# Hybrid trunk kernel, one core: the fifth weight slot's rounding, the memory heads' root and the last top-8 rounds in another order

## The chip, the cores and the metric

The kernel runs on one core of a Trainium2 chip. The metric is the device time of one execution in microseconds, as the median of several runs. The kernel before takes 1940.16 us (median of 3 runs, 1937.23 to 1944.58).

## The reference, cut to what matters

Two layers work on x (512 tokens by 1024, float32). Each layer is a SwiGLU block (FFN1), a mix of three groups of heads, and a second SwiGLU block (FFN2):

```python
for l in range(DEPTH):                                     # DEPTH = 2
    x = x + 0.5 * swiglu(rms_norm(x, ffn1_norm[l]), ...)   # D_FF = 2816
    z = rms_norm(x, mix_norm[l]) @ w_in[l]
    aq, ak, av, iq, ik, iw, pu, mq = split(z)
    y_attn = dsa_attention(...)   # 8 heads x 64; each query keeps its 128 best keys by an index score
    y_pool = multiscale_pool(pu, ...)
    y_mem = memory_attention(mq, rms_norm(mem) @ w_mem_kv[l], ...)  # 4 heads, 256 memory tokens
    x = x + concatenate([y_attn, y_pool, y_mem]) @ w_out[l]
    x = x + 0.5 * swiglu(rms_norm(x, ffn2_norm[l]), ...)
```

In the memory attention, keys and queries are normalised per head (a root mean square over 64 values, `mk` and `mq`). The 128 best keys of a query are found in 16 rounds: each takes the 8 largest values of a score row and overwrites them.

## The kernel before, in words

**Weights.** All weights come as a stream of 326 slots of 128x1024 float32, in a ring of 4 buffers. A slot passes through four hands: SyncE loads it from memory (`raw`, L373, after the low part of the slot 4 places before has landed); ScalarE rounds it (`w_hi`, L987) and writes its negative (`w_lo`, L988); GpSimd issues a DMA that adds `raw` to that negative (L418), so `w_lo` becomes the low part; TensorE multiplies. Every product is three matmuls (high by high, high by low, low by high). `round_ahead(l, n)` (L980) is ScalarE's step: it waits until slot n is used up and slot n+4 is loaded, and rounds slot n+4. The first three slots of the kernel are rounded by ScalarE, VectorE and GpSimd directly.

**FFN.** Each slot of gate or up weights gives one 128x512 bank of PSUM. VectorE multiplies the bank by the inverse root `r` (L1241 gate, L1244 up; the latter frees the pair of banks, `gu_free`), ScalarE applies Silu (L1004) and rounds the product (L1007), VectorE makes its low part (L1248, L1250). `r` comes from the sum of squares (TensorE, `token_sums`), a root on ScalarE (`root`, L977) and a reciprocal on VectorE (L1216). In the first FFN of the kernel `token_sums` stands between slots 2 and 3. ScalarE's order there is: `prepare` (the rounding of x, squares, and slot 3), `root`, then the loop over pairs of chunks, each of which begins with a `round_ahead`: slot 4 before the first Silu, slot 5 after it.

**Mix.** TensorE's order is written out by hand (L668 to L799): index queries and keys, values, `aq` and `ak` with the top-8 rounds on VectorE beside them, the memory's keys and values (`project_kv`), `mq`, the spread of the keys' inverse roots over the rows (L783), the first five of eight steps of the first `pu` slot (`pool_slot`), the sums of squares of the `mq` heads (`heads_sum(2)`, L654, into bank 6), the other three steps, the transposes of the memory keys (L795, into bank 4), and the transposes of the `mq` root (`root_columns(2)`, L664). Then two waits (L818, L819), and the attention: 48 units in pairs, `logits(n)` for units n and n+1, into banks 0, 1 and 4.

ScalarE in the same stretch: `kv` out of PSUM (L1105), the root of the memory keys (L1108), squares of `mq`, the rounding of the scaled keys and of `mq` (`split_hi`, L1075, six in this stretch), `zmk_hi` (the memory keys out of bank 4, L1122, which waits for the transposes), `head_root(2)` (the `mq` root out of bank 6, L1080), then the exponentials.

VectorE: low part of the keys' inverse root (L1368), the squares and sums of the memory keys (L1374, L1376, after `kv`), `evacuate_z(8)` and the normalised memory keys (L1383), `evacuate_z(9)` (`mq`, L1264), four products of the keys with their spread inverse root (L1393, out of banks 4 to 7, `zn_ready`), two top-8 rounds (L1324, L1327), the mask from the scores (L1399), the low part of the memory keys (L1402, out of bank 4, `mk_lo_ready`), and the first `pu` chunk out of bank 2 (L1264, counted in `proj_ready`).

Of the kernel before, what the change touches and what calls it, by code (L numbers as in the profile page):

```python
# [38 lines left out]
FC = FF // P  # L39
# [7 lines left out]
MIX_BASE = {}  # L47
# [62 lines left out]
def build(nc, x_t, mem_t, weights, pool_w, params, consts, out):  # L110
# [8 lines left out]
    def place(name, cols, at, dt=f32, parts=P):  # L119
        return nc.alloc_sbuf_tensor_at(name, [parts, cols], dt, offset=at)  # L120
# [3 lines left out]
    def new(name, cols, dt=f32, parts=P):  # L124
        at = cursor[0]
        cursor[0] += -(-cols * 4 // 64) * 64
        return place(name, cols, at, dt, parts)
# [12 lines left out]
    r = new("r", T)  # L140
# [16 lines left out]
    u = place("u", 2 * T, a_hi_at + 4 * tile_b)  # L157
# [46 lines left out]
    bank = [nc.alloc_psum_tensor(f"bank{i}", [P, 512], f32) for i in range(8)]  # L204
    logit_bank = [bank[0], bank[1], bank[4]]

    def chunk(t, j, n=T, size=None):
        return t[:, j * n:j * n + (size or n)]
# [4 lines left out]
    def sem(name):  # L213
        return nc.alloc_semaphore(name)
# [48 lines left out]
    mk_lo_ready = sem("mk_lo_ready")  # L263
# [103 lines left out]
    with nc.Block() as block:  # L367
# [130 lines left out]
        def _(pe):  # L498
# [7 lines left out]
            def mm(out_, lhsT, rhs, start=True, stop=True):  # L506
                return nc.tensor.matmul(out_, lhsT, rhs, start=start, stop=stop, skip_group_check=True)  # L507
# [131 lines left out]
            def mix(l):  # L639
# [176 lines left out]


                pe.wait_ge(proj_ready, (l + 1) * PROJ - 1)  # L818
                pe.wait_ge(mk_lo_ready, l + 1)  # L819

                def pool_part(ks):

# [28 lines left out]
                def logits(n):  # L851

                    i, h, is_mem, blocks = unit(n)
                    if n >= 2:
                        pe.wait_ge(lm_ready, l * UNITS + (n - 1))
                    j = h // 2
                    if i == TT - 1:

                        pe.wait_ge(zlo_ready, l * ZT + ((2 * QT if is_mem else QT) + j + 1))
                    if is_mem:  # L860
                        keys = slice(j * MEM, (j + 1) * MEM)
                        (qh, ql), (kh, kl) = (zmq_hi[j], zmq_lo[j]), (zmk_hi[:, keys], zmk_lo[:, keys])
                    else:
                        (qh, ql), (kh, kl) = (zq_hi[j], zq_lo[j]), (zk_hi[j], zk_lo[j])
                    for part, (zq, zk) in enumerate(((qh, kh), (qh, kl), (ql, kh))):
                        for half in range(2):
                            p = slice(half * HD, (half + 1) * HD)
                            last = mm(logit_bank[(n + half) % 3][:, 0:blocks * P],
                                      zq[p, i * P:(i + 1) * P], zk[p, 0:blocks * P],
                                      part == 0, part == 2)  # L870
                            if part == 2:
                                last.then_inc(logit_done[half], 1)
# [88 lines left out]
        def _(act):  # L961
            def prepare(l, ph, gain, last_slot):

                for j in range(DC):
                    act.wait_ge(x_new, (l * 3 + ph) * DC + (j + 1))
                    nc.scalar.activation(chunk(h_hi, j), chunk(x, j), ACT.Copy,  # L966
                                         scale=par[:, ds(l * PARAMS + (gain + j), 1)])\
                        .then_inc(hi_ready, 1)
                for half in range(2):
                    s = slice(half * 4 * T, (half + 1) * 4 * T)  # L970
                    nc.scalar.activation(sq[:, s], x[:, s], ACT.Square).then_inc(sq_ready, 1)
                round_ahead(l, last_slot)

            def root(l, ph):
                act.wait_ge(consts_loaded, 16)
                act.wait_ge(sum_done, l * 3 + (ph + 1))
                nc.scalar.activation(r[:, :], bank[4][:, :], ACT.Sqrt, bias=con(C_EPS),  # L977
                                     scale=1.0 / D).then_inc(rms_ready, 1)

            def round_ahead(l, n, off=0):  # L980

                pos = place_of(l, n + RING)
                s = slice(pos * SLOT, (pos + 1) * SLOT)

                act.wait_ge(slot_done, off + (l * SLOTS + n + RING + 1))
                act.wait_ge(w_loaded[pos], off * (16 // RING) + 16 * ((l * SLOTS + n + RING) // RING + 1))
                nc.scalar.activation(w_hi[:, s], raw[:, s], ACT.Copy).then_inc(w_hi_done, 1)  # L987
                nc.scalar.activation(w_lo[:, s], raw[:, s], ACT.Copy, scale=-1.0)\  # L988
                    .then_inc(w_neg_done, 1)

            def ffn(l, e):
                at = FFN_BASE[e]
                prepare(l, 2 * e, (G_FFN1, G_FFN2)[e], at - 1)
                root(l, 2 * e)
                nc.scalar.preload_act_table(ACT.Silu)

                with act.Fori(0, FC // 2) as i:
                    f = i * 2
                    for half in range(2):
                        done = (l * 2 + e) * FC + f + (half + 1)  # L1000
                        g = chunk(t1, half)
                        round_ahead(l, at + 2 * half, f * 2)
                        act.wait_ge(gate_ready, done)
                        nc.scalar.activation(g, g, ACT.Silu).then_inc(silu_ready, 1)  # L1004
                        round_ahead(l, at + 2 * half + 1, f * 2)
                        act.wait_ge(prod_ready, done)
                        nc.scalar.activation(a_hi[:, ds(f * T + half * T, T)], chunk(t2, half),  # L1007
                                             ACT.Copy).then_inc(a_hi_ready, 1)

                down = at + 2 * FC  # L1010
                rounds = (FC - RING) // RING
                with act.Fori(0, rounds) as i:
                    for off in range(RING):
                        round_ahead(l, down + off, i * RING)

                for n in range(rounds * RING, FC - RING if l == LAYERS - 1 and e == 1 else FC - 1):
                    round_ahead(l, down + n)

            def mix(l):
# [23 lines left out]
                n = 0  # L1043
# [33 lines left out]
                def head_root(g):  # L1077

                    act.wait_ge(zsum_done, l * ROOT_GROUPS + (g + 1))
                    nc.scalar.activation(hrms[g][:, :], bank[6][:, :], ACT.Sqrt, bias=con(C_EPS),  # L1080
                                         scale=1.0 / HD).then_inc(hrms_ready, 1)
# [30 lines left out]
                for j in range(QT, 2 * QT):  # L1112
# [4 lines left out]
                split_hi(2 * QT + 1)  # L1117


                act.wait_ge(mkt_done, l + 1)  # L1120
                act.wait_ge(gain_ready, l + 1)
                nc.scalar.activation(zmk_hi, bank[4][:, :], ACT.Copy,  # L1122
                                     scale=gain_qk[:, 1:2]).then_inc(mk_hi_ready, 1)
                head_root(2)

                def pool_hi(i):

# [61 lines left out]
        def _(dve):  # L1189
# [65 lines left out]
            def mix(l):  # L1255
# [5 lines left out]
                def evacuate(j, slot, out_, in_, rr):  # L1261

                    dve.wait_ge(slot_done, l * SLOTS + (RING + slot + 1))
                    V.tensor_tensor(out=out_, in0=in_, in1=rr, op=ALU.mult).then_inc(proj_ready, 1)  # L1264
# [30 lines left out]
                n = 0  # L1295
# [39 lines left out]
                def rounds(n):  # L1335
                    for _ in range(n):
                        take_largest(l * DVE_CHAIN + links[0])
                        links[0] += ROUND_CHAIN

                def evacuate_z(j):  # L1340
                    name, i = ("aq", "ak", "mq")[j // QT], j % QT
                    evacuate(4 + j, MIX_BASE[name] + i, chunk(z, j), bank[j % 4][:, :], r[:, :])
# [26 lines left out]
                                op=ALU.subtract).then_inc(hr_lo_ready, 1)  # L1369


                dve.wait_ge(kv_ready, (l + 1) * MT)
                keys = kv[:, :].rearrange("p (i c) -> p i c", c=T)[:, :, 0:MEM]
                link(l, V.tensor_tensor(out=mk_sq[:, :].rearrange("p (i c) -> p i c", c=MEM),  # L1374
# [6 lines left out]
                for i in range(MT):  # L1381
# [3 lines left out]
                        in0=kv[:, i * T:i * T + MEM].rearrange("p (h d) -> p h d", d=HD),  # L1385
                        in1=mk_rms[:, s].unsqueeze(2).broadcast_to([P, MEM_HEADS, HD]), op=ALU.mult)
                last.then_inc(mk_n_ready, 1)
                evacuate_z(2 * QT + 1)
                dve.wait_ge(gain_ready, l + 1)
                for s in range(QT):  # L1390
# [1 line left out]
                    t = chunk(z, QT + s)  # L1392
                    V.scalar_tensor_tensor(out=t, in0=t, scalar=gain_qk[:, 0:1], in1=bank[4 + s][:, :],  # L1393
                                           op0=ALU.mult, op1=ALU.mult).then_inc(zn_ready, 1)
                rounds(2)


                dve.wait_ge(dve_chain, l * DVE_CHAIN + links[0])
                V.tensor_scalar(score[:, :], score[:, :], TAKEN, NEG, ALU.not_equal,  # L1399
                                ALU.mult).then_inc(bias_ready, 1)  # L1400
                dve.wait_ge(mk_hi_ready, l + 1)
                V.scalar_tensor_tensor(out=zmk_lo, in0=bank[4][:, :], scalar=gain_qk[:, 1:2],  # L1402
                                       in1=zmk_hi.bitcast(f32), op0=ALU.mult,
                                       op1=ALU.subtract).then_inc(mk_lo_ready, 1)
                evacuate(14, MIX_BASE["pu"], chunk(u, 0), bank[2][:, :], r[:, :])
                dve.wait_ge(bias_ready, l + 1)
                dve.wait_ge(rq_ready, l * 2 + 1)

# [183 lines left out]
```

## Time and profile before

| | |
|---|---|
| median of 3 runs | 1940.16 us (1937.23 to 1944.58) |
| profiled execution, its own time | 1940.32 us |
| its span | 1938.5 us |
| TensorE busy | 1909.4 us, 99% of the span |
| ScalarE / VectorE / GpSimd busy | 958.4 / 617.4 / 347.9 us |
| mean granted TensorE clock | 0.996 |

The time is 1.8 us longer than the span. Busy shares are means over stages with different limits. A wait is shown with the engine, line and tile that ended it. The granted clock of a stretch is 1.00 at the upper of TensorE's two levels (2.4 GHz) and 0.50 at the lower (1.2 GHz).

### The profile page before, as it was taken

How to read it: one execution, taken by the hardware profiler on the slowest of the kernel's cores; microseconds unless marked ns; L12 is line 12 of the kernel's file. 1: busy time of each engine (PE TensorE's matmuls, PEld its weight loads, DVE VectorE, ACT ScalarE, POOL GpSimd, SP SyncE). 2: the span in 40 equal slices, each digit the busy share in tenths (PEclk: the TensorE clock that was granted, in tenths of full speed). 3: DMA queues.
4: the chain of work that ended last, by engine and by line, in shares of the span. 5: the costliest groups of instructions: out<-in, count | busy, mean ns of one | idle time of the engine just before them, and what ended most of it. 6: DMA issues, size and time to landing. Idle time of an engine off the chain costs nothing.

```text
span 1938.5 us, 25996 instructions
## 1 busy us (share of the span) xinstructions
PE 1909.4 (99%) x9100; PEld 1550.9 (80%) x9100; DVE 617.4 (32%) x1181; ACT 958.4 (49%) x1294; POOL 347.9 (18%) x397
## 2 busy tenths in 40 slices
PE   7999999999999999999999999999999999999999
PEld 5888888877668888888888888888876688888887
DVE  5222210268663322220052222004776442222101
ACT  5444443565665544443364444336656564444432
POOL 1111111112421111111111111111216011111110
PEclk9999999999999999999999999999999999999999
DMA  6888888778336888888878888888780379888885
GB/s 200 209 189 193 194 196 195 184 186 193 81 88 163 203 193 192 193 193 196 192 183 206 189 191 190 193 195 199 179 209 19 87 184 224 189 200 187 192 195 141
DMA packets 96105, 348.15 MB, mean 180 GB/s; under 512 B 10800, under 2 KB 11056, under 8 KB 95792
## 3 DMA queue, kind: packets, MB, share of 16 engines
q0 software_dynamic: 46512, 169.37, 49.4%
q1 hardware_dynamic: 48960, 175.67, 27.8%
q10 hardware_dynamic: 576, 2.36, 0.3%
q8 instruction: 36, 0.59, 0.1%
q14 instruction: 21, 0.17, 0.0%
HBM read 175.91 MB, written 2.10 MB: 92 GB/s over the span
## 4 chain that ended last, share of the span: by engine, by line
PE 96%; DVE 1%; issue 1%; ACT 1%; DMA 1%; SPq 0%; DVEq 0%; ACTq 0%; POOLq 0%
PE bank L507 95%; PE bank L880 1%; DMA x<-x_t 0%; DVE x L1226 0%; DMA w_lo<-raw 0%; DVE z L1393 0%; DVE pt L358 0%; DVE score L1327 0%; DVE t L1430 0%; DVE top L1324 0%; ACT prob L1142 0%; DVE score L1399 0%; ACT w_hi L987 0%; ACT a_hi L1158 0%; ACT t L1142 0%
## 5 line engine op out<-in xcount | busy, mean ns | idle before, releaser
L987 ACT ACTIVATE w_hi<-raw 128x1024 fp32r<-128x1024 f32 x323 | 342.1, 1059 | 838.3 <-PE bank L507 805.7
L507 PE MATMUL bank<-h_hi,w_hi 128*128 128x512 f32 x1648 | 649.6, 394 | 13.9 <-ACT h_hi L966 8.8
L507 PE MATMUL bank<-h_hi,w_lo 128*128 128x512 f32 x1648 | 644.6, 391 | 0.0
L507 PE MATMUL bank<-h_lo,w_hi 128*128 128x512 f32 x1648 | 628.5, 390 | 0.0
L418 POOL DMA_DIRECT2D w_lo<-raw x323 | 278.3, 867 | 1508.0 <-ACT w_lo L988 1471.1
L507 PEld LDWEIGHTS bank<-h_hi,w_hi 128*128 128x128 f32 x1648 | 311.3, 189 | 87.2 <-issue 15.3
L507 PEld LDWEIGHTS bank<-h_hi,w_lo 128*128 128x128 f32 x1648 | 311.3, 189 | 65.2
L507 PEld LDWEIGHTS bank<-h_lo,w_hi 128*128 128x128 f32 x1648 | 310.4, 188 | 65.8 <-issue 1.4
L988 ACT ACTIVATE w_lo<-raw 128x1024 fp32r<-128x1024 f32 x323 | 336.6, 1042 | 0.0
L507 PE MATMUL bank<-a_hi,w_hi 128*128 (+1 forms) x832 | 324.6, 390 | 0.0
L507 PE MATMUL bank<-a_lo,w_hi 128*128 (+1 forms) x832 | 323.8, 389 | 0.0
L507 PE MATMUL bank<-a_hi,w_lo 128*128 (+1 forms) x832 | 323.7, 389 | 0.0
L1226 DVE SCALAR_TENSOR_TENSOR x<-bank,x 128x512 f32<-128x512 f32 x48 | 32.7, 691 | 513.2 <-PE bank L507 513.2
L507 PEld LDWEIGHTS bank<-a_hi,w_hi 128*128 128x128 f32 x832 | 156.2, 188 | 33.8 <-issue 1.4
L507 PEld LDWEIGHTS bank<-a_lo,w_hi 128*128 128x128 f32 x832 | 156.2, 188 | 32.3
L507 PEld LDWEIGHTS bank<-a_hi,w_lo 128*128 128x128 f32 x832 | 156.2, 188 | 32.2
L1244 DVE TENSOR_TENSOR t<-bank,r 128x512 f32<-128x512 f32 x88 | 60.8, 691 | 379.9 <-PE bank L507 379.9
L1241 DVE TENSOR_TENSOR t<-bank,r 128x512 f32<-128x512 f32 x88 | 60.8, 691 | 160.2 <-PE bank L507 160.2
L1250 DVE TENSOR_TENSOR a_lo<-t,a_hi 128x512 f32 x88 | 60.9, 692 | 114.4 <-ACT a_hi L1007 114.4
L1248 DVE TENSOR_TENSOR t<-t,t 128x512 f32<-128x512 f32 x88 | 60.9, 692 | 11.7 <-ACT t L1004 1.4
L1004 ACT ACTIVATE t<-t 128x512 f32<-128x512 f32 x88 | 54.0, 614 | 4.5 <-DVE t L1241 4.5
L1007 ACT ACTIVATE a_hi<-t 128x512 f32 x88 | 54.0, 613 | 0.0
(149 smaller groups left out, 1135.3 us busy)
## 6 DMA issues: line engine op xcount, KB each, us to landing
raw<-weights SPq DMA_DIRECT2D x326, 512.0 KB, 4.6
w_lo<-raw POOLq DMA_DIRECT2D x323, 512.0 KB, 5.9
x<-x_t SPq DMA_DIRECT2D x4, 512.0 KB, 7.7
mem<-mem_t ACTq DMA_DIRECT2D x2, 1024.0 KB, 7.0
out_t<-x SPq DMA_DIRECT2D x8, 256.0 KB, 2.1
const<-consts SPq DMA_DIRECT2D x1, 481.5 KB, 10.2
wpool<-pool_w ACTq DMA_DIRECT2D x2, 128.0 KB, 7.0
par<-params SPq DMA_DIRECT2D x1, 38.0 KB, 3.1
```

Source lines behind the costliest of these rows:

```text
L418: G.dma_start(w_lo[:, s], raw[:, s], accum_op=ALU.add).then_inc(w_ready[pos], 16)
L507: return nc.tensor.matmul(out_, lhsT, rhs, start=start, stop=stop, skip_group_check=True)
L880: last = nc.tensor.transpose(bank[2 + n % 2][:, b * P:(b + 1) * P], prob[n % 4][:, b * P:(b + 1) * P], con(C_ID, P))
L987: nc.scalar.activation(w_hi[:, s], raw[:, s], ACT.Copy).then_inc(w_hi_done, 1)
L988: nc.scalar.activation(w_lo[:, s], raw[:, s], ACT.Copy, scale=-1.0)\
L1004: nc.scalar.activation(g, g, ACT.Silu).then_inc(silu_ready, 1)
L1007: nc.scalar.activation(a_hi[:, ds(f * T + half * T, T)], chunk(t2, half), ACT.Copy).then_inc(a_hi_ready, 1)
L1226: V.scalar_tensor_tensor(out=chunk(x, j), in0=bank[j][:, :], scalar=scale, in1=chunk(x, j), op0=ALU.mult, op1=ALU.add)\
L1241: V.tensor_tensor(out=g, in0=bank[2 * half][:, :], in1=r[:, :], op=ALU.mult).then_inc(gate_ready, 1)
L1244: V.tensor_tensor(out=h, in0=bank[2 * half + 1][:, :], in1=r[:, :], op=ALU.mult).then_inc(gu_free, 1)
L1248: V.tensor_tensor(out=h, in0=g, in1=h, op=ALU.mult).then_inc(prod_ready, 1)
L1250: V.tensor_tensor(out=a_lo[:, ds(f * T + half * T, T)], in0=h, in1=a_hi[:, ds(f * T + half * T, T)].bitcast(f32), op=ALU.subtract).then_in ...
```

## The change

On ScalarE, the first FFN of the kernel rounds slot 4 ahead of `root`, and the loop's first pair of chunks is written out before the loop without that `round_ahead`. In the mix, `head_root(2)` goes ahead of `zmk_hi` on ScalarE. On VectorE, one of the last two top-8 rounds goes ahead of the memory keys' squares, the other ahead of `evacuate_z(9)`; the first `pu` chunk goes ahead of the low part of the memory keys. On TensorE, the wait for that low part moves from the front of the attention to the second pair of logits.

```diff
@@ TensorE, mix
                 pe.wait_ge(proj_ready, (l + 1) * PROJ - 1)
-                pe.wait_ge(mk_lo_ready, l + 1)
...
                     if n >= 2:
                         pe.wait_ge(lm_ready, l * UNITS + (n - 1))
+                    if n == 2:
+                        pe.wait_ge(mk_lo_ready, l + 1)
@@ ScalarE, ffn
                 prepare(l, 2 * e, (G_FFN1, G_FFN2)[e], at - 1)
+                ahead = l == 0 and e == 0
+                if ahead:
+                    round_ahead(l, at)
                 root(l, 2 * e)
                 nc.scalar.preload_act_table(ACT.Silu)
...
-                with act.Fori(0, FC // 2) as i:
-                    f = i * 2
+                def two_chunks(f, rounded=False):
                     for half in range(2):
...
-                        round_ahead(l, at + 2 * half, f * 2)
+                        if not (rounded and half == 0):
+                            round_ahead(l, at + 2 * half, f * 2)
...
+                if ahead:
+                    two_chunks(0, True)
+                with act.Fori(1 if ahead else 0, FC // 2) as i:
+                    two_chunks(i * 2)
@@ ScalarE, mix
+                head_root(2)
                 act.wait_ge(mkt_done, l + 1)
                 act.wait_ge(gain_ready, l + 1)
                 nc.scalar.activation(zmk_hi, bank[4][:, :], ACT.Copy,
                                      scale=gain_qk[:, 1:2]).then_inc(mk_hi_ready, 1)
-                head_root(2)
@@ VectorE, mix
+                rounds(1)
                 dve.wait_ge(kv_ready, (l + 1) * MT)
...
                 last.then_inc(mk_n_ready, 1)
+                rounds(1)
                 evacuate_z(2 * QT + 1)
...
-                rounds(2)
...
+                evacuate(14, MIX_BASE["pu"], chunk(u, 0), bank[2][:, :], r[:, :])
                 dve.wait_ge(mk_hi_ready, l + 1)
                 V.scalar_tensor_tensor(out=zmk_lo, ...).then_inc(mk_lo_ready, 1)
-                evacuate(14, MIX_BASE["pu"], chunk(u, 0), bank[2][:, :], r[:, :])
```

## Rows read from the trace of the kernel before

**Rows 1.** The page: busy time, share of the span and instructions of each engine.
```profile
PE 1909.4 (99%) x9100; PEld 1550.9 (80%) x9100; DVE 617.4 (32%) x1181; ACT 958.4 (49%) x1294; POOL 347.9 (18%) x397
```

**Rows 2.** TensorE's waits in the whole span: us in total, times, longest.
```profile
PE bank L507 <- DMA w_lo<-raw: 5.1, 1, 5.1
PE bank L880 <- DVE pt L358: 4.9, 9, 0.8
PE bank L507 <- DVE u L1264: 3.3, 2, 1.7
PE bank L664 <- ACT hrms_mq L1080: 2.7, 2, 1.4
```

**Rows 3.** Timeline of TensorE at the start; start, length, idle before and releaser.
```profile
39.84 0.79 PE L507 MATMUL bank<-h_hi,w_hi 128*128 128x512 f32 x1 [5.08 <-DMA w_lo<-raw]
...
48.09 0.39 PE L507 MATMUL bank<-h_hi,w_hi 128*128 128x512 f32 x1
```

**Rows 4.** Timeline of TensorE before the attention of layer 0.
```profile
503.44 0.60 PE L795 MATMUL bank<-const,mk_n 128*128 128x128 f32 x4
505.40 0.66 PE L664 MATMUL bank<-const,hrms_mq 128*128 128x128 f32 x4 [1.36 <-ACT hrms_mq L1080]
```

**Rows 5.** Stretches: us; busy PE, PEld, DVE, ACT, POOL; granted clock; DMA share; GB/s.
```profile
18.00:19.00 1.00, 1.00 (x6) 0.84 (x5) 1.00 (x1) 1.00 (x2) 0.66 (x1) 1.00 0.09 37
22.80:28.25 5.45, 5.45 (x26) 4.51 (x25) 1.88 (x2) 0.00 (x0) 0.00 (x0) 1.00 0.62 156
39.84:48.40 8.56, 8.56 (x26) 6.80 (x27) 2.50 (x5) 3.81 (x6) 1.72 (x2) 0.67 1.00 210
1463.20:1469.00 5.80, 5.80 (x17) 3.72 (x17) 1.43 (x4) 1.52 (x4) 0.00 (x0) 0.51 0.00 0
```

**Rows 6.** Chain that ended last: the first 40 matmuls of the attention, layers 0 and 1.
```profile
507.72 8.86 PE bank L507 x40
...
1463.20 11.44 PE bank L507 x40
```

**Rows 7.** Timelines of ScalarE, VectorE and GpSimd at the start.
```profile
29.35 1.28 ACT L977 ACT_TABLE_LOAD   x1 [9.57 <-PE bank L507]
...
35.65 0.68 DVE L1244 TENSOR_TENSOR t<-bank,r 128x512 f32<-128x512 f32 x1
...
38.86 0.86 POOL L418 DMA_DIRECT2D w_lo<-raw  x1 [2.76 <-ACT w_lo L988]
```

**Rows 8.** Landing of the low-part DMAs that GpSimd issued at 20.40 and at 38.86.
```profile
DMA to landing us min/median/max: 4.7/4.7/4.7
...
DMA to landing us min/median/max: 5.5/5.5/5.5
```

**Rows 9.** Timelines of VectorE, ScalarE and TensorE before the attention of layer 1.
```profile
1450.00 0.76 DVE L1383 TENSOR_TENSOR mk_n<-kv,mk_rms 128x256 f32<-128x256 f32 x2
1451.53 0.69 DVE L1264 TENSOR_TENSOR z<-bank,r 128x512 f32<-128x512 f32 x1 [0.77 <-PE bank L507]
1452.26 2.72 DVE L1393 SCALAR_TENSOR_TENSOR z<-z,gain_qk,bank 128x512 f32<-128x512 f32 x4
...
1453.04 3.65 ACT L1075 ACTIVATE a_hi<-z 128x512 fp32r<-128x512 f32 x6 [0.15 <-DVE z L1393]
...
1455.73 1.07 PE L507 MATMUL bank<-t,const 128*32 128x512 f32 x8
...
1458.91 0.60 PE L795 MATMUL bank<-const,mk_n 128*128 128x128 f32 x4
```

**Rows 10.** Timeline of VectorE before the attention of layer 0.
```profile
490.45 0.69 DVE L1374 TENSOR_TENSOR mk_sq<-kv 128x512 f32<-128x512 f32 x1 [2.50 <-ACT kv L1105]
...
496.06 0.69 DVE L1264 TENSOR_TENSOR z<-bank,r 128x512 f32<-128x512 f32 x1 [2.69 <-PE bank L507]
...
499.42 1.47 DVE L1324 MAX8 top<-score 128x8 f32<-128x512 f32 x3
...
502.38 1.47 DVE L1324 MAX8 top<-score 128x8 f32<-128x512 f32 x3
```

More of the change, by code:

```diff
@@ L993, in ffn @@
                 prepare(l, 2 * e, (G_FFN1, G_FFN2)[e], at - 1)
+                ahead = l == 0 and e == 0
+                if ahead:
+                    round_ahead(l, at)
                 root(l, 2 * e)
                 nc.scalar.preload_act_table(ACT.Silu)
-                with act.Fori(0, FC // 2) as i:
-                    f = i * 2
+                def two_chunks(f, rounded=False):
                     for half in range(2):
-                        done = (l * 2 + e) * FC + f + (half + 1)
+                        done = f + ((l * 2 + e) * FC + half + 1)
                         g = chunk(t1, half)
-                        round_ahead(l, at + 2 * half, f * 2)
+                        if not (rounded and half == 0):
+                            round_ahead(l, at + 2 * half, f * 2)
                         act.wait_ge(gate_ready, done)
```

## The prediction

> **What bounds the kernel now.** I read the page first: TensorE is busy for 99% of the span [rows 1], so nothing that another engine does more quickly counts unless TensorE stands still for it. The next view is therefore TensorE's waits [rows 2]. Three of its groups are the ones that the edits touch: one wait of 5.1 us for a low part of a weight slot, two waits (3.3 us together) for the first `pu` chunk, and two (2.7 us) for the `mq` root. Together that is 11.1 us. The nine waits for `pt` (4.9 us) lie inside the attention and are touched by no edit. The timelines then say where each wait lies: the long one at 34.76 to 39.84 [rows 3], the others just before the attention of either layer [rows 4]. The last view is the granted clock over stretches [rows 5]. After the long stop it is 0.67 on average, so part of that stretch ran at the lower level (1.2 GHz), and in layer 1 the stretch after the two stops shows 0.51, nearly all at the lower level. What the engine did before both falls was to stand still. That is a second price of the waits, and the chain shows its size: the same 40 matmuls took 8.86 us in layer 0 and 11.44 in layer 1 [rows 6].
>
> **Edit 1, slot 4 ahead of the first root.** Two ScalarE instructions move. Now they follow the root and both table loads; the GpSimd DMA behind them lands at 39.8, where TensorE resumes [rows 3]. In the new place they need slot 0 used up and slot 4 loaded. ScalarE is idle for 9.57 us up to 29.35 [rows 7], that is from 19.8; the DMA share has fallen to 0.09 at 18 to 19 us [rows 5], so I take the early loads, slot 4 among them, as landed by then. Slot 0's last matmul ends near 21 by TensorE's timeline (16 matmuls with `h_lo` end at 22.9, of which the first 8 are slot 0's). So rounding takes ScalarE from about 21 to 23, the DMA can be issued by 24 and lands 4.7 to 5.5 us later [rows 8], before 30. The root at 29.35 is not delayed: 6 us of idle time cover it. If that cover were gone, root, reciprocal and all of what follows would be late one for one. SyncE's queue gains too: its load of slot 8 waits for this landing and moves forward by some 10 us.
>
> The wait does not vanish, since two others stand behind it. TensorE's slot 4 writes the banks of slots 0 and 1, freed by VectorE's L1244, which ends at 36.33 [rows 7] and hangs on the root, not on slot 4. So TensorE starts slot 4 at 36.4. One slot takes 5.45 us at the upper clock [rows 5]: it is through at 41.9. Slot 5 is rounded after the first Silu, which waits for the same VectorE work, so its DMA is issued at 38.86 as now [rows 7]. It lands 4.7 to 5.5 us later [rows 8], at 43.6 to 44.4. I take 43.6: the later landing had the load of slot 8 beside it, and this load is now gone from there. TensorE begins slot 5 at 43.6 instead of 48.09 [rows 3]: **4.5 us** gained (3.7 at the other end). In it is the fall of the clock: slot 4 took 48.09 - 39.84 = 8.25 us instead of 5.45, so a fall costs 2.8. Whether the two new stops (1.7 and 1.7 us) make it fall too is not in this trace; layer 0 has stops of 1.36 and 1.67 us [rows 2, 4] without slow matmuls behind them, layer 1 has the same ones with a fall. I take none, with 2.8 for one as the other bound.
>
> **Edit 2, the `mq` root ahead of the memory keys.** In layer 0 TensorE waits 1.36 us for the root and runs the root's transposes at 505.40 [rows 4]. `heads_sum(2)` precedes the last three steps of the `pu` slot, so ScalarE can take the root while TensorE still multiplies; the six roundings ahead of it take 3.65 us in a row [rows 9]. Then the root's transposes follow those of the memory keys at 504.04 + 0.66 = 504.70 [rows 4].
>
> **Edits 3 and 4, rounds and `pu` chunk.** One round takes 502.38 - 499.42 = 2.96 us [rows 10]. Two of them stand between the scaled keys and the `pu` chunk now, and the chunk comes when they, the mask and the memory keys' low part are through. In the new order VectorE has the mask done by about 501 and waits for the `pu` slot itself, whose last matmul ends as the L795 row begins, 503.4 to 503.6; with 0.7 for the chunk it is ready at 504.3, before 504.70. So logits start at 504.7 instead of 507.72 [rows 6]: **3.0 us** in layer 0. The first round lies in an idle stretch of 2.50 us and the second in one of 2.69 [rows 10]; they overhang by some 0.3 each, so `evacuate_z(9)` comes 0.6 late; behind it are queued the four products, and TensorE's `heads_sum(2)` needs the third (it overwrites the bank that this product reads). It has 1.4 us to spare (layer 1's rows show the same distance: the third product is done by 1452.26 + 3 x 0.68 = 1454.3, the sums start at 1455.73 [rows 9]), so the overhang costs nothing in layer 0. The wait for the memory keys' low part now stands before the second pair of logits. ScalarE takes the keys at 504.1 to 504.8, VectorE the low part by 505.6; the second pair comes 3 us after the first, at 507.8. It is covered by 2 us; beyond that TensorE's whole queue would wait one for one.
>
> **Layer 1** has less room. The second round starts when the normalised keys end (1450.00 + 0.76 [rows 9]) and lasts 2.96, to 1453.65, where `evacuate_z(9)` stood at 1451.53: 2.1 late. The third product moves from 1454.3 to 1456.4, and `heads_sum(2)`, now at 1455.73, waits 0.8 us. ScalarE's roundings come 2.1 later too, and the root behind them is done near 1459.7; TensorE, 0.8 late, has the memory keys' transposes from 1459.7 to 1460.3, so the root still suffices. Its transposes end at 1460.95 and logits start there instead of 1463.20 [rows 6]: **2.25 us**. With one stop of 0.8 us in place of two of 1.36 and 1.68, I take it that the clock no longer falls: 11.44 - 8.86 = **2.6 us** [rows 6], with nothing as the other bound.
>
> **Sum.** 4.5 + 3.0 + 2.25 + 2.6 = 12.3 us. Behind the four places TensorE runs on without waits that hang on an absolute time, so the gain carries to the end. The profiled execution took 1940.3 us (span 1938.5), which is the median of the runs within 0.2: 1940.3 - 12.3 = **1928.0 us**. A difference of 0.5%, 9.7 us, is about what a measurement of this kernel can tell from no change; the forecast is 0.63%.
>
> **Rivals.**
> - *The clock falls again in the stops that remain.* For it: layers 0 and 1 had the same stops and only one of them fell. Against it: each new stop is shorter than the pairs of stops now. One fall in slot 5 or in a layer costs 2.6 to 2.8: 1930.7. In slot 4 it costs less, since 36.4 + 8.25 = 44.65 is only 1.05 past 43.6: 1929.1. Two: 1933.4. The Trainium skill (TensorE: Matmul & The Clock Gate, "What's actually happening") says that the monitor behind the clock runs freely, so the same kernel shows different numbers of slow matmuls from run to run; by that rule a fall is partly chance, which the two layers here bear out.
> - *VectorE's moved rounds take the place of the wait.* For it: the second round overhangs by 2.1 us in layer 1, whose memory keys came late behind a weight load, and that may fall otherwise in another execution. Then `heads_sum(2)` waits in both layers and the two layers' 5.25 us go: 1933.3.
> - *The change does not do what it says at the start.* If slot 4's load lands only near 29, its rounding is no earlier than the root and nothing of the 4.5 us comes: 1932.5. Against it is the DMA share of 0.09.
> - *Slower.* ScalarE's queue is in order: the root now stands behind a wait for slot 4's load and slot 0's end. Held until t, the root is late by t + 2 - 29.35, and with it the reciprocal, the freed banks and every slot. From a hold of about 40 us on, the 12.3 us are lost and the kernel is slower than before. Nothing in the rows holds ScalarE that long.
>
> **How the numbers follow.** Forecast 0.62, clock 0.18, rounds 0.12, start without effect 0.05, slower 0.03. The range has the forecast with the spread of runs (the lowest run shown lies 2.9 us under its median): 1925.0; upward it takes in one or two falls and the rounds: 1933.5. Under 1930.5 (faster by over 0.5%) lie nearly all of the forecast and under half of the clock case: 0.66. Within 0.5% lies the rest but the last rival: 0.31. Slower: 0.03.
>
> **What would show it.** TensorE's waits: the 5.1 us wait gone, in its place two of about 1.7 us, ended by VectorE's L1244 near 36.4 and by the low part of slot 5 near 43.6; the rows for `u` and `hrms_mq` gone; in layer 1 a wait of 0.8 us before `heads_sum(2)`. The first 40 matmuls of the attention in 8.9 us in both layers. Wrong would be a granted clock near 0.5 after 36 us or after the heads' sums, a root later than 29.35, or logits that start later than 1 us after the last transposes.

## The result and the profile after

The changed kernel takes 1927.17 us (median of 4 runs, 1925.39 to 1927.92) against 1941.09 us before (4 runs). The ratio is 0.9928, with a 95% interval of 0.9914 to 0.9942, so the change is 0.7% faster. The profiled execution took 1927.92 us with a span of 1926.1, 12.4 us under the span before.

TensorE's waits of the changed kernel (us in total, times, longest; to be read against [rows 2]; left out in both are the wait for the first rounded `x`, 8.8 us before and 9.0 now, and entries of 0.6 us and less):

```profile
PE bank L881 <- DVE pt L358: 5.1, 10, 0.8
PE bank L507 <- DVE t L1253: 1.7, 1, 1.7
PE bank L507 <- DMA w_lo<-raw: 1.6, 3, 1.2
```

The waits for the first `pu` chunk and for the `mq` root are gone. The 5.1 us wait at the start is gone too, and two shorter ones stand in its place. The timelines of TensorE, ScalarE and GpSimd at the start show them (L1253 is L1244 of the kernel before):

```profile
36.70 0.49 PE L507 MATMUL bank<-h_hi,w_hi 128*128 128x512 f32 x1 [1.72 <-DVE t L1253]
43.66 0.50 PE L507 MATMUL bank<-h_hi,w_hi 128*128 128x512 f32 x1 [1.21 <-DMA w_lo<-raw]
...
29.58 1.28 ACT L978 ACT_TABLE_LOAD   x1 [6.21 <-PE bank L507]
...
23.97 0.86 POOL L418 DMA_DIRECT2D w_lo<-raw  x1 [2.37 <-ACT w_lo L989]
39.10 0.86 POOL L418 DMA_DIRECT2D w_lo<-raw  x1 [14.27 <-ACT w_lo L989]
```

Slot 4's DMA is issued at 23.97 instead of 35.24, and ScalarE still has 6.21 us idle ahead of the root. Slot 5's DMA is issued at 39.10, 0.24 us later than before, and it is now the last to arrive. The granted clock over the stretches with both stops (columns as in [rows 5]) stays at the upper level:

```profile
34.70:38.74 4.04, 2.33 (x11) 1.70 (x10) 2.23 (x4) 2.74 (x4) 0.00 (x0) 1.00 0.00 0
36.70:43.60 6.90, 5.75 (x24) 4.42 (x24) 3.26 (x5) 6.90 (x9) 1.72 (x2) 1.00 0.46 85
```

Before the attention of layer 1, TensorE's timeline has no idle mark left (sums of squares, transposes of the keys, transposes of the root, first logits), and VectorE waits for TensorE:

```profile
1449.16 1.06 PE L507 MATMUL bank<-t,const 128*32 128x512 f32 x8
1452.35 0.60 PE L795 MATMUL bank<-const,mk_n 128*128 128x128 f32 x4
1452.78 0.60 PE L664 MATMUL bank<-const,hrms_mq 128*128 128x128 f32 x4
1453.31 0.74 PE L507 MATMUL bank<-a_hi 64*128 64x512 f32 x4
...
1445.08 0.68 DVE L1273 TENSOR_TENSOR z<-bank,r 128x512 f32<-128x512 f32 x1
1452.54 0.69 DVE L1273 TENSOR_TENSOR u<-bank,r 128x512 f32<-128x512 f32 x1 [3.43 <-PE bank L507]
```

VectorE's second round follows its work on the memory keys, and ScalarE takes these out of PSUM behind a rounding that waits for a weight load. These are ScalarE's waits for that load, first in layers 0 and 1 of the kernel before, then in layers 0 and 1 of the changed one:

```profile
487.26 1.06 ACT L987 ACTIVATE w_hi<-raw 128x1024 fp32r<-128x1024 f32 x1 [2.14 <-DMA raw<-weights]
1444.66 1.06 ACT L987 ACTIVATE w_hi<-raw 128x1024 fp32r<-128x1024 f32 x1 [4.11 <-DMA raw<-weights]
...
484.70 1.06 ACT L988 ACTIVATE w_hi<-raw 128x1024 fp32r<-128x1024 f32 x1 [3.82 <-DMA raw<-weights]
1435.29 1.06 ACT L988 ACTIVATE w_hi<-raw 128x1024 fp32r<-128x1024 f32 x1 [1.72 <-DMA raw<-weights]
```

The late layer of the changed kernel is therefore layer 0. There the four products of the keys and TensorE's sums of squares run like this:

```profile
493.69 0.68 DVE L1273 TENSOR_TENSOR z<-bank,r 128x512 f32<-128x512 f32 x1
494.28 2.71 DVE L1404 SCALAR_TENSOR_TENSOR z<-z,gain_qk,bank 128x512 f32<-128x512 f32 x4
...
496.49 1.06 PE L507 MATMUL bank<-t,const 128*32 128x512 f32 x8
```

The third product ends near 496.3 (an estimate: 494.28 and three quarters of 2.71), 0.2 us ahead of the sums that need it. In the runs below that stop there, the distance is 0.2 us too, so layer 0 had no slack left.

The first matmuls of the attention stand in the chain that ended last as one unbroken piece in either layer, at the upper clock in both (against 8.86 and 11.44 [rows 6]):

```profile
500.69 8.84 PE bank L507 x41
...
1453.38 8.84 PE bank L507 x41
```

Places that both traces have give the account:

| place | before | after | gain so far |
|---|---|---|---|
| TensorE begins slot 5 | 48.09 | 43.66 | 4.4 |
| keys' transposes, layer 0 | 503.44 | 499.66 | 3.8 |
| first logits, layer 0 | 507.72 | 500.62 | 7.1 |
| keys' transposes, layer 1 | 1458.91 | 1452.35 | 6.6 |
| first logits, layer 1 | 1463.20 | 1453.31 | 9.9 |
| end of span | 1938.5 | 1926.1 | 12.4 |

So each preparation of the attention gave 3.3 us and the clock in layer 1 gave 2.5. On the way to the keys' transposes 0.65 us went back in layer 0 and 0.54 in layer 1. The trace marks a low part of a weight slot that landed late in each of them (start to start 0.55 and 0.62 us, where 0.23 is usual), which is 0.3 and 0.4 us of it:

```profile
477.77 0.39 PE L507 MATMUL bank<-w_hi,a_lo 128*128 128x512 f32 x1
478.32 0.50 PE L507 MATMUL bank<-w_hi,a_hi 128*128 128x512 f32 x1 [0.16 <-DMA w_lo<-raw]
...
1438.62 0.39 PE L507 MATMUL bank<-h_hi,w_lo 128*128 128x512 f32 x1
1439.24 0.47 PE L507 MATMUL bank<-h_hi,w_hi 128*128 128x512 f32 x1 [0.24 <-DMA w_lo<-raw]
```

### The profile page after: what moved, and what is told of

Read it like the earlier page. It is cut to its first block, busy times and chain, and to the rows that moved or that the text cites. A ratio compares the mean times of both kernels' runs of the same rounds, so it can differ in the third digit from the quotient of the medians.

```text
span 1926.1 us, 25986 instructions
## 1 busy us (share of the span) xinstructions
PE 1904.4 (99%) x9100; PEld 1546.9 (80%) x9100; DVE 616.9 (32%) x1181; ACT 958.7 (50%) x1294; POOL 349.2 (18%) x397
## 4 chain that ended last, share of the span: by engine, by line
PE 95%; DVE 2%; DMA 2%; ACT 1%; issue 1%; SPq 0%; DVEq 0%; ACTq 0%; POOLq 0%
PE bank L507 93%; PE bank L881 1%; DMA w_lo<-raw 1%; DVE h_lo L1212 0%; DMA raw<-weights 0%; DVE x L1235 0%; DVE t L1440 0%; DVE pt L358 0%; DVE r L1225 0%; ACT w_lo L989 0%; ACT prob L1151 0%; ACT w_hi L988 0%; ACT t L1151 0%; ACT a_hi L1167 0%; PE bank L664 0%
## 5 line engine op out<-in xcount | busy, mean ns | idle before, releaser
L1253 DVE TENSOR_TENSOR t<-bank,r 128x512 f32<-128x512 f32 x88 | 60.8, 691 | 379.2 <-PE bank L507 379.2
L1011 ACT ACTIVATE a_hi<-t 128x512 f32 (+1 forms) x88 | 54.0, 614 | 0.0
```

The lines of the kernel that those rows point to most:

```text
L1253: V.tensor_tensor(out=h, in0=bank[2 * half + 1][:, :], in1=r[:, :], op=ALU.mult).then_inc(gu_free, 1)
```

## The experiments

The theory is the prediction's: at each place only the wait that ends last counts, and taking it away uncovers the next. The rival named with each run says otherwise. The kernels were timed in four sittings, each beside the kernel before; ratios are to that. The kernel before had medians of 1939.37 to 1941.60 us in them, so the traces carry the verdicts on single microseconds. Each trace is of one execution.

**Edit 1 alone** (the mix as before):

```diff
+                ahead = l == 0 and e == 0
+                if ahead:
+                    round_ahead(l, at)
                 root(l, 2 * e)
...
-                        round_ahead(l, at + 2 * half, f * 2)
+                        if not (rounded and half == 0):
+                            round_ahead(l, at + 2 * half, f * 2)
```

> Edit 1 alone. Theory (in each place only the wait that ends last counts, and removing it uncovers the next): TensorE begins slot 5 near 43.7 us instead of 48.1, so 4.4 us less, about 1936.7; before both attentions the two stops of 1.4 and 1.7 us stay, and the clock may fall there (2.6 us each). Rival (the start's wait is only moved, the gain comes from the layers): within 2 us of the kernel before, 1939 to 1941.

Measured: 1937.46 us, ratio 0.9987 (0.9978 to 0.9996). TensorE began slot 5 at 43.24, after stops of 1.72 and 1.20 us, with the clock at its upper level. That is 4.85 us before 48.09, of which 0.3 is an earlier first matmul, so the theory's place and size hold in the trace. The span is only 3.1 us shorter, since in this execution the clock fell in layer 0 as well (the 40 matmuls took 10.42 us instead of 8.86). The trace speaks against the rival: the first stage gives its 4.4 us by itself. The time alone would not, since the interval of the ratio is 0.8 to 4.3 us.

**Edits 2 to 4 alone** (the changed kernel with edit 1 taken back):

> Edits 2 to 4 without edit 1. Theory: logits start 0.9 us after the memory keys' transposes begin instead of 4.3, so 3.4 us per layer, 6.8 together, and 2.6 more for each fall of the clock that no longer happens: 1930 to 1934; the 5.1 us wait and the slow matmuls behind it stay. Rival (VectorE's moved rounds stop TensorE at the heads' sums): 3.0 us or less in all, 1938 to 1941.

Measured: 1931.46 us, ratio 0.9956 (0.9942 to 0.9970). The wait of 5.08 us at the start stayed, followed by a stretch of 5 us at a granted clock of 0.50. Logits began 0.97 us after the start of the keys' transposes in both layers, with no fall of the clock. The theory holds; no stop at the heads' sums appeared here.

**Edit 2 alone:**

```diff
+                head_root(2)
                 act.wait_ge(mkt_done, l + 1)
...
-                head_root(2)
```

> Edit 2 alone on the kernel before. Theory: the wait for the memory queries' root goes, but the first pool chunk is no earlier, so its wait grows from 1.7 to 3.0 us and logits start where they did: no change (within 0.3 us in the trace; about 1941). Rival (waits add up): 1.36 us per layer, 2.7 together, 1938.4.

Measured: 1941.99 us, ratio 1.0006 (0.9996 to 1.0015). TensorE's waits:

```profile
PE bank L507 <- DVE u L1264: 6.5, 2, 3.3
```

The two waits for the root are gone and the two waits for `pu` have grown from 3.3 to 6.5 us together, to the same end: logits began 4.29 us after the start of the keys' transposes in layer 0, 4.28 before. The waits do not add up; the theory holds.

**The changed kernel without edit 2:**

```diff
-                head_root(2)
                 act.wait_ge(mkt_done, l + 1)
...
+                head_root(2)
```

> The changed kernel without edit 2. Theory: one stop of 1.4 us before the transposes of the root comes back in each layer, nothing behind it, since the pool chunk is ready: 2.7 us slower than the changed kernel, 1929.9, and a stop this short leaves the clock at its upper level. Rival (edit 2 was only worth something with the rounds still in their old place): no difference, 1927.2.

Measured: 1931.25 us, ratio 0.9956 (0.9942 to 0.9969). The root's stop came back with 1.35 us in each layer (2.7 together), so edit 2 is worth that once the rounds are out of the way. But layer 1 of this execution shows a second wait, on the scaled keys, with slow matmuls behind it. Timelines of TensorE, ScalarE and VectorE, and the clock:

```profile
1453.09 1.52 PE L507 MATMUL bank<-t,const 128*32 128x512 f32 x8 [1.98 <-DVE z L1404]
1454.54 0.80 PE L507 MATMUL bank<-h_hi,w_hi 128*128 128x512 f32 x1
...
1441.30 1.06 ACT L988 ACTIVATE w_hi<-raw 128x1024 fp32r<-128x1024 f32 x1 [6.14 <-DMA raw<-weights]
1444.49 0.69 DVE L1384 TENSOR_TENSOR mk_sq<-kv 128x512 f32<-128x512 f32 x1 [3.53 <-ACT kv L1114]
...
1455.00:1457.00 2.00, 2.00 (x6) 1.52 (x6) 0.00 (x0) 0.30 (x1) 2.00 (x3) 0.51 0.00 0
```

ScalarE waited 6.14 us for a weight load, the memory keys left PSUM behind that rounding, VectorE's squares, second round and scaled keys all came late, and TensorE's sums waited 1.98 us. This is the wait that the prediction put at 0.8 us for layer 1; it depends on how late the load is and is not in every execution.

**The two rounds back in their old place, the rest changed:**

```diff
-                rounds(1)
                 dve.wait_ge(kv_ready, (l + 1) * MT)
...
-                rounds(1)
                 evacuate_z(2 * QT + 1)
...
+                rounds(2)
```

> The changed kernel with the last two top-8 rounds back behind the scaled keys. Theory: the pool chunk comes when rounds (6.0 us) and mask (0.9) are through, some 2.3 us after the root's transposes end, so one stop of 2.3 us per layer: 4.6 us slower than the changed kernel, 1931.8; with a fall of the clock 2.6 more for each. Rival (the new order of pool chunk and low part is enough): under 1 us slower, 1928.

Measured: 1934.73 us, ratio 0.9975 (0.9964 to 0.9986):

```profile
PE bank L507 <- DVE u L1273: 5.2, 2, 2.6
```

One stop of 2.6 us per layer, and in layer 1 the clock fell behind it. Of the mix's edits, the rounds are the one whose loss costs most; the rival is out.

**The `pu` chunk back behind the low part of the memory keys:**

```diff
-                evacuate(14, MIX_BASE["pu"], chunk(u, 0), bank[2][:, :], r[:, :])
                 dve.wait_ge(mk_hi_ready, l + 1)
                 V.scalar_tensor_tensor(out=zmk_lo, ...).then_inc(mk_lo_ready, 1)
+                evacuate(14, MIX_BASE["pu"], chunk(u, 0), bank[2][:, :], r[:, :])
```

> The changed kernel with the pool chunk again behind the low part of the memory keys on VectorE. Theory: the low part waits for ScalarE's high part, which follows the transposes by 0.7 us, so the pool chunk is ready 1.5 us after the root's transposes end: 1.5 us per layer, 3.0 slower than the changed kernel, 1930.2. Rival (with the rounds gone VectorE has time for both): no difference, 1927.2.

Measured: 1931.51 us, ratio 0.9961 (0.9947 to 0.9976):

```profile
PE bank L507 <- DVE u L1273: 3.5, 2, 1.7
PE bank L507 <- DVE z L1404: 1.4, 2, 0.8
```

The stop is 1.7 us per layer instead of the expected 1.5: this edit, too, is needed beside the others. No run puts TensorE's wait for the low part of the memory keys back in front of the attention. In layer 0 of the changed kernel that low part ended at 501.77 and the first logits began at 500.62, so an estimate from these two is 1.2 us per layer; it is not tested. In both layers of this execution the scaled keys were late by 0.84 and 0.55 us (ScalarE had waited 4.24 and 3.94 us for the weight load).

**Slot 5 ahead of the first root as well** (a step beyond the change):

```diff
                     round_ahead(l, at)
+                    round_ahead(l, at + 1)
...
-                        round_ahead(l, at + 2 * half + 1, f * 2)
+                        if not (rounded and half == 0):
+                            round_ahead(l, at + 2 * half + 1, f * 2)
```

> The changed kernel with slot 5 rounded ahead of the first root as well (ScalarE has 6.2 us idle there, the rounding takes 2.0). Theory: the 1.2 us wait for slot 5's low part goes and nothing takes its place, since slots 6 and 7 come 2 us earlier too: 1.2 us faster than the changed kernel, 1926.0; root at 29.6 us as before. Rival (the next slot's low part or VectorE's banks wait instead): no difference in the trace's end, 1927.2.

Measured: 1925.30 us, ratio 0.9931 (0.9915 to 0.9947). At the start the trace has only the stop of 1.72 us for VectorE's banks, which ends at 35.78; none for slot 5, 6 or 7. ScalarE kept 4.27 us idle ahead of the root. The theory holds in the trace; against the changed kernel the time alone does not tell.

**The first sum of squares in the middle of slot 2, on top of that:**

```diff
-                        if up and between:
-                            between(l, ph)
...
                         for k in range(DC):
+                            if not up and k == DC // 2 and between:
+                                between(l, ph)
```

> As the run with slot 5 ahead, and the first sum of squares on TensorE stands in the middle of slot 2 instead of behind it, 2.7 us earlier. Theory: the root, the reciprocal and the freed banks come 2.7 us earlier, before slot 3 ends, so the 1.7 us wait for VectorE goes too: 2.9 us faster than the changed kernel, 1924.3. Rival (the sum of squares itself is not ready, and TensorE waits in the middle of slot 2): no gain or a new wait ended by VectorE's sums, 1926 to 1928.

Measured: 1923.59 us, ratio 0.9919 (0.9904 to 0.9934). TensorE took the sums at 24.98 without a wait, the root began at 26.09, and from the first matmul on TensorE's waits have no entry of the start left:

```profile
PE bank L507 <- ACT h_hi L967: 8.3, 1, 8.3
PE bank L881 <- DVE pt L358: 5.0, 9, 0.8
PE bank L507 <- issue: 1.0, 3, 0.4
```

The rival's wait for VectorE's sums did not come. The span, 1922.3 us, is 3.8 below the changed kernel's, of which 2.9 are the two stops; TensorE also began its first matmul 0.7 us earlier in that execution.

**Both rounds ahead of the second `mq` chunk** (doubles what may be late):

```diff
-                rounds(1)
                 dve.wait_ge(kv_ready, (l + 1) * MT)
...
-                rounds(1)
+                rounds(2)
                 evacuate_z(2 * QT + 1)
```

> The changed kernel with both moved rounds between the normalised memory keys and the second memory-query chunk (doubles what stands ahead of that chunk). Theory: the scaled keys come 2 to 3 us later, and TensorE's sums of squares of the memory queries stand still for the third of them: 2.8 us in layer 0, 0.7 to 1.6 us in layer 1, so 3 to 4.5 us slower than the changed kernel, 1930 to 1932, and a fall of the clock (2.6) where a stop is near 3 us. Rival (VectorE has slack for both there): no such wait, 1927.2.

Measured: 1932.86 us, ratio 0.9950 (0.9933 to 0.9966):

```profile
PE bank L507 <- DVE z L1403: 4.6, 2, 2.9
...
1454.12 1.94 PE L507 MATMUL bank<-t,const 128*32 128x512 f32 x8 [2.91 <-DVE z L1403]
```

The stop at the heads' sums is made at will: 1.64 us in layer 0 and 2.91 in layer 1. Behind the longer one the clock fell: the granted clock was 0.50 from 1454 to 1456, and the eight sums took 1.94 us instead of 1.06. The sum of the stops is as expected, but the layers are the other way round: ScalarE had waited 2.12 us for the weight load in layer 0 and 4.01 in layer 1. The load, not the layer, goes with the size of the stop.

**The second round behind the scaled keys, with the early sums:**

```diff
-                rounds(1)
                 evacuate_z(2 * QT + 1)
...
                                            op0=ALU.mult, op1=ALU.mult).then_inc(zn_ready, 1)
+                rounds(1)
```

> As the run with the early sums, and the second round stands behind the scaled keys, in VectorE's 2.2 to 3.4 us idle ahead of the pool chunk. Theory: the scaled keys are no longer late whatever the weight load does, no wait of TensorE on them remains, and the pool chunk is just in time (round 3.0 and mask 0.8 end 0.2 us before the slot does): same as the run with the early sums where that had no such wait, 1923.6, logits 1.0 us after the start of the keys' transposes. Rival (the round makes the pool chunk late): logits 0.5 us or more later in each layer, 1924.6 or more.

Measured: 1923.17 us, ratio 0.9904 (0.9887 to 0.9920). ScalarE waited 3.95 and 4.20 us for the weight load in this execution, as long as in the runs that stopped, and no wait on the scaled keys appeared. The third product ended 1.4 us ahead of the sums in either layer (by the same estimate as above), against 0.2 in layer 0 of the changed kernel. A load as late as the one of 6.14 us was not seen with this order. Logits came 1.16 us after the keys' transposes instead of 0.97, since the mask behind the round took 1.45 us instead of 0.77 (last section). That is 0.2 us per layer, in the rival's direction but less than its 0.5.

**Memory keys out of PSUM ahead of the rounding, with the early sums:**

```diff
-                round_ahead(l, MIX_BASE["kv"] + 3)
+                act.wait_ge(slot_done, l * SLOTS + MIX_BASE["kv"] + 3 + RING + 1)
                 act.wait_ge(rmem_ready, l + 1)
...
+                round_ahead(l, MIX_BASE["kv"] + 3)
```

> As the run with the early sums, and ScalarE takes the memory keys and values out of PSUM ahead of the rounding that waits for a weight load. Theory: the keys' squares on VectorE no longer start behind that load (1.7 to 6.1 us of waiting in the runs so far), so both rounds end earlier; in an execution without a late load nothing changes: 1923.6, and VectorE's idle time ahead of the pool chunk grows by 1 to 3 us. Rival (ScalarE's root of the memory keys, now behind the rounding, is as late as before): the normalised keys come no earlier, same idle time as before.

Measured: 1923.44 us, ratio 0.9909 (0.9893 to 0.9926). The keys left PSUM 18.3 us before their transposes in both layers (13.1 to 15.2 in the changed kernel), no wait on the scaled keys appeared, and VectorE's idle time ahead of `pu` is 3.00 and 2.98 us. The expected growth by 1 to 3 us did not come: 2.18 and 3.43 in the changed kernel, 3.35 and 3.36 in the run with the early sums. In the latter and here the keys' squares follow the first round with no idle time, so VectorE's own queue holds them. The weight load in this execution came early (0.59 us of waiting), so whether this order also stands a late one is not shown.

The three kernels with the early sums (1923.2 to 1923.6 us) beat the changed kernel in the trace; their ratios cannot be told from each other.

## Why the prediction was right, step by step

- **Start, forecast 4.5 us, measured 4.4.** The two waits behind the one removed were named with their enders and came at 36.70 and 43.66 (forecast 36.4 and 43.6). Slot 5 landed 4.5 us after its issue, a little under the bounds of 4.7 to 5.5. The second stop was 1.21 us, not 1.7: slot 4 began 0.3 us later than forecast and kept TensorE busy for 5.75 us instead of 5.45, while slot 5 came when forecast. The root began at 29.58, which is later than the 29.35 that was named as a sign of being wrong; but the sums of squares ahead of it also came 0.23 us later, as did TensorE's first matmul (by 0.2), and ScalarE was idle until then. The clock did not fall, in this execution or in the five others that have both stops.
- **Layer 0, forecast 3.0, measured 3.3 from transposes to logits.** The step is right, its size a little off: the two sets of transposes now run into each other, and logits begin 0.96 us after the first instead of the 1.26 that I added from the rows. The 0.65 us given back before it were not in the forecast. That the two rounds cost nothing here came out right by luck: against the keys' transposes, `evacuate_z(9)` began 1.4 us later than before, not 0.6, and this used up the 1.4 us that the forecast had to spare. (The two overhangs of the prediction add up to 0.46 + 0.27 = 0.73, not 0.6.)
- **Layer 1, forecast 2.25, measured 3.3.** The wait of 0.8 us at the heads' sums did not appear, and the rest is the 0.3 us of layer 0. The step that failed is the one that took the lateness of the memory keys in layer 1 of the profile before as given: ScalarE waited 1.72 us for the weight load there now, 4.11 before, and `evacuate_z(9)` began 0.1 us later against the transposes, not 2.1. The runs without edit 2, with the `pu` chunk late and with both rounds together show the mechanism itself, with 0.55 to 2.91 us; behind waits of 3.94 and 4.24 us for the load the stops were 0.55 and 0.84, so 0.8 was a fair price for a load as late as in the profile before.
- **Clock in layer 1, forecast 2.6, measured 2.5.** With no stop left the same matmuls took 8.84 us. The other bound (nothing) did not occur. How much of this an execution of the kernel before has to lose is partly chance: in the two profiles with that pair of stops (the kernel before and edit 1 alone) the clock fell in three of four layers.
- **Sum, forecast 12.35, measured 12.4.** Part of the agreement is chance: 1.4 us more than forecast in the two layers, and 1.2 us given back on the way to them.
- **Edits that I costed together need each other.** Without edit 2 2.7 us come back, without the rounds 5.2, without the `pu` chunk's new place 3.5 (each before any fall of the clock), and edit 2 alone gives nothing.

## What to carry to other kernels

Before taking a wait away, list what else would have released the engine at that place and when; the gain is the distance to the next of these, and edits to one place are priced together. Where an in-order queue holds a step that another engine needs behind a wait for a load, its slack differs from execution to execution: move work into idle time that begins after that step rather than ahead of it. A removed stop on TensorE is worth more than its length where the granted clock falls behind it.

## What the runs showed of the hardware

**Short stops and the clock.** In the profiles of these kernels a stop by itself of up to 1.72 us never brought the granted clock down. Two stops close together did: 1.36 and 1.67 us, with 0.7 us of work between them, did in three of four layers. Longer single ones did sometimes: 1.98 us did (layer 1 without edit 2), 2.6 us did in layer 1 and not in layer 0 of the run with late rounds, 2.91 us did (both rounds together), 3.26 us did in layer 0 and not in layer 1 of the run with edit 2 alone, and the 5.1 us at the start did in all three profiles that have it. Two stretches of the run with edit 2 alone:

```profile
510.00:512.00 2.00, 2.00 (x6) 1.33 (x5) 0.60 (x2) 1.49 (x4) 0.00 (x0) 0.50 0.00 0
...
1469.00:1472.00 3.00, 3.00 (x16) 1.96 (x15) 1.39 (x5) 1.48 (x5) 0.00 (x0) 1.00 0.00 0
```

The Trainium skill (TensorE: Matmul & The Clock Gate, "What's actually happening") says that the monitor runs freely; by that rule the same stop may or may not cost a fall, and the trace agrees. Falls that come in some executions only are also a likely reason for the wide spread of the runs with such stops (1935.1 to 1944.0 over 23 runs of the kernel before in one sitting, against 1925.4 to 1927.9 over 4 of the changed one). The mean granted clock of each run goes the same way: of the 12 runs with edit 2 alone, the one at 0.999 took 1934.73 us and the eleven at 0.994 to 0.996 took 1939.31 to 1943.40. That the stops are what sets the spread was not tested.

**The mask and GpSimd.** The mask is one VectorE instruction (128x1152, both sides in SBUF); it took 0.95 us before, 0.77 in the changed kernel and 1.45 with the second round behind the scaled keys. In all three GpSimd was taking low parts of z beside it, six subtractions of 1.29 us each. The fences show the mask in layer 0 and the subtractions beside it, for the kernel before (GpSimd's last two), the changed kernel and the run with the round behind (GpSimd's first four in both):

```profile
505.46 0.95 DVE L1399 TENSOR_SCALAR score<-score 128x1152 f32<-128x1152 f32 x1
503.29 2.50 POOL L482 TENSOR_TENSOR a_lo<-z,a_hi 128x512 fp32r<-128x512 f32 x2
```

```profile
496.91 0.77 DVE L1409 TENSOR_SCALAR score<-score 128x1152 f32<-128x1152 f32 x1
495.77 5.55 POOL L482 TENSOR_TENSOR a_hi<-z,a_hi 128x512 fp32r<-128x512 f32 x4 [7.63 <-ACT a_hi L1084]
```

```profile
494.01 1.44 DVE L1411 TENSOR_SCALAR score<-score 128x1152 f32<-128x1152 f32 x1
489.79 5.05 POOL L482 TENSOR_TENSOR a_hi<-z,a_hi 128x512 fp32r<-128x512 f32 x4 [6.34 <-ACT a_hi L1086]
```

Each mask began inside a subtraction: the sixth, which ended at 505.79, the first, which ended at 497.06, and the fourth, which ended at 494.84. Each mask ended 0.61 or 0.62 us after that subtraction, at 506.41, 497.68 and 495.45, however early it had begun. And the subtraction that came next took 1.81 us in the changed kernel and 1.79 in the run with the round behind, instead of 1.29 (in the kernel before there was none left). The Trainium skill (SBUF — State Buffer, "SBUF: two separate sides") describes a port pair that VectorE and GpSimd share as an exclusive lock, held for a whole instruction; the trace agrees, in both directions.
